# Two transformer blocks on one core: the turns of operands move into the product tiles, and TensorE no longer meets the other engines between stages

### What does this kernel compute?

```python
# first block, each layer i
h = rmsnorm(x, attn_norm[i]);  proj = h @ w_in[i]            # 13 splits
y_a = diff_attention(...)             # 4 heads x 2, keys masked by chunks of 64
y_b = stick_breaking_attention(...)   # log_sigmoid, reversed cumsum over keys, exp
y_c = dsa_attention(...)              # keys chosen: top 64 of an index score, then softmax
merged = gates[0]*(y_a @ w_br_a) + gates[1]*(y_b @ w_br_b) + gates[2]*(y_c @ w_br_c)
x = x + merged @ w_out[i]
x = x + jnp.square(jax.nn.relu(rmsnorm(x, mlp_norm[i]) @ w_up[i])) @ w_down[i]
x = x + jax.nn.sigmoid(rmsnorm(x, ple_norm[i]) @ w_ple_gate[i]) * (p[i] @ w_ple_proj[i])
# second block, each layer
proj = h @ w_in[layer]                # retention, hgrn2 scan, sliding window, three gates
y_a = (silu(rg) * rms_norm(retention(...))) @ ret_w_out
y_b = (silu(hg) * norm(hgrn2_scan(...))) @ hgrn_w_out
y_c = swa_with_sinks(...) @ swa_w_out
h = layer_norm(ALPHA*h + (sig(ga)*y_a + sig(gb)*y_b + sig(gc)*y_c) @ w_o)
h = layer_norm(ALPHA*h + (swiglu(h) if layer == 0 else moe_swiglu(h, top 2 of 8 experts)))
```

### Which lines change?

1. **No `turn` stages.** A turn is a record (`turned`: source, destination, banks, which banks wait for the source) that a product tile carries under `turns`: {tile: [(turn, banks, part)]}. PE does the transposes before the tile (part 0) or between its four k-rows (parts 1 to 3). ACT copies the turned banks at the start of that tile's step, ahead of splitting the tile two further on; DVE writes the low parts there. A source announces halves by the semaphore `source_ready`, and a tile waits for the low parts of the banks that it reads.
2. **No meeting for PE.** ACT and DVE still wait for each other at every stage. PE waits for both (`enter`) only ahead of the first tile that carries a turn in a stage, or ahead of the first work that reads what the stage before left. The first tile of `hgrn_scale` and the lead tiles of `pairs` come before that.
3. **First block, order.** The c columns past 4096 and part of the b columns move from the projection stage into `pairs` A, with the normalisation and rotation of c beside them; two tiles are held back to the end of `pairs` A, and the index scores stand inside these. The sums of the index scores and the eight top rounds go into the four stick passes: one round ahead of the wait for the cumulative matmuls, one behind the weights, in pass 0 the sums and round 0, in pass 3 rounds 5, 6 and 7. The `index` stage keeps the ties and two of the four gate tiles; the other two go to `pairs` C.
4. **Probabilities.** ACT copies both halves in one instruction of 768 columns; DVE's copy goes.
5. **MLP.** Its result is added in halves, the first after the last but one tile, the second after the last. The next turn's first half stands in the last down tile (part 2).
6. **Gate and embedding input.** Order: first half of the gate, projection (into MERGED), second half of the gate; the gate's tanh is multiplied in when the half is done.
7. **Layer norms** sit at the start of the product, MLP or router stage that reads them; statistics of the first half are taken earlier, and the last step releases halves.
8. **Scan.** In layer 1 the bounds (`bounds0` to `bounds2`) are computed beside an earlier product, and the forget gate's logarithm comes at step 5 instead of 7.
9. **DMAs on ACT's queue**: the embedding input is asked for at the start of the MLP instead of in the gate product; the norm rows at the first tile of w_o and of the MLP (or in the router stage); the router's weights at the start of the router stage; the bounds beside the earlier product.

Core of the diff:

```diff
-            eng.drain().then_inc(stage_done, 1)
-            eng.wait_ge(stage_done, barriers(n + 1))
...
+            def enter(n):
+                if n > entered[0]:
+                    pe.wait_ge(act_done, n)
+                    pe.wait_ge(dve_done, n)
+                    entered[0] = n
...
+            def step(st, p, n, inside={}):
+                at = {**inside}
+                for t, banks, part in turns_of(p, n):
+                    enter(st["n"])
+                    if part == 0:
+                        turn_banks(t, banks)
+                    else:
+                        at[part] = lambda t=t, banks=banks: turn_banks(t, banks)
+                parts = p["tiles"][n]["rows"] if at else 1
+                for part in range(parts):
+                    if part in at:
+                        at[part]()
+                    tile_step(p, n, part, parts)
...
+            def step(p, n):                      # ACT
+                turns(p, n)
+                if n == 0 and "load" in p:
+                    load_rows(p["load"])
+                ahead(p, n)
+                norm_squares(p, n)
+                norm_wait(p, n)
...
+            for st in stages:                    # ACT; DVE the same with act_done
+                act.wait_ge(dve_done, st["n"])
+                if st["kind"] in run:
+                    run[st["kind"]](st)
+                act.drain().then_inc(act_done, 1)
...
+        b_cols = product("copy", "w_in", l, 1536, 1536, lhs="HT", first=1536, layer=l, scaled=True,
+                         beside={0: "qk_gain c", 1: "index_squares", 2: "index_scale", 3: "index_rope", 4: "qk_rope0 c", 5: "qk_rope1 c"})
+        c_cols = product("copy", "w_in", l, 4096, 836, lhs="HT", first=4096, layer=l, scaled=True,
+                         beside={1: "qk_squares c", 2: "qk_sums c", 3: "qk_scale c"})
+        add("pairs", use="A", layer=l, lead=(1, 1), hold=2, sticks_need=b_cols["tiles"][3], parts=[c_cols, b_cols])
...
+        products(product("merge", "w_br_c", ..., turned=yc, source=True, turns={1: [(merged, [0, 1], 3)]}),
+                 product("resid", "w_out", ..., turned=merged, source=True,
+                         turns={0: [(merged, [2, 3], 3)], 3: [(x, [0, 1], 0)]}))
+        add("mlp", use="relu2", ..., turned=x, ple=l,
+            turns={0: [(x, [2, 3], 2)], len(up_down) - 1: [(xp, [0, 1], 2)]})
...
-                    v.tensor_copy(PT[:, 1], PS[:, 6, 0:384]).then_inc(probs_dve, 1)
-                    nc.scalar.activation(PT[:, 0], PS[:, 5, 0:384], ACT.Copy).then_inc(probs_act, 1)
+                    nc.scalar.activation(PT[:], PS[:, 5:7, 0:384], ACT.Copy).then_inc(probs_act, 1)
...
                     ahead(*fill[2 * n])                  # sticks, DVE
+                    if n == 0:
+                        index_sums(0)
+                        index_sums(1)
+                    else:
+                        index_top(2 * n - 1)
                     dve.drain()
                     dve.wait_ge(stick_later, m)
...
                 for n, tile in enumerate(st["tiles"]):   # mlp, DVE
+                    if n == len(st["tiles"]) - 1:
+                        add_half(0)
+                        if two:
+                            ln_stats(0)
+                    turns(st, n)
...
                 split_to(st["h0"] + len(st["tiles"]) + SPLIT - 1)
+                add_half(1)
```

More of the change, by code:

```diff
@@ L194, in schedule @@
-        add("turn", src="P", cols=[3072 + k * P for k in range(4)], dst="YT", chunks=4, gain=None)
-        products(product("merge", "w_br_c", l, 0, D, rows=4, lhs="YT", gate="G", first_branch=False))
-        add("turn", src="MERGED", dst="HT", chunks=KD, gain=None, half=True)
-        products(product("resid", "w_out", l, 0, D, lhs="HT", alpha=1.0))
-        add("turn", src="X", dst="HT", chunks=KD, gain=("mlp_norm", l))
-        add("mlp", use="relu2", norm=True, scaled=True, tiles=list(ffn_tiles(None, "w_up", "w_down", l, [(c, NB) for c in range(0, 4 * D, NB)], False)))
@@ new lines, in schedule @@
+        add("pairs", use="C", layer=l, lead=(0, 1), hold=1, parts=[
+            product("gate", "w_in", l, 4932 + 2 * D + NB, NB, lhs="HT", gate="G", first=NB, scaled=True),
+            product("merge", "w_br_a", l, 0, D, rows=4, lhs="YT", gate="MERGED", first_branch=True, turned=ab),
+            product("merge", "w_br_b", l, 0, D, rows=4, lhs="YT", chunk=4, gate="GB", first_branch=False, turned=ab,
+                    turns={1: [(yc, [0, 1], 1)]})])
+        merged = turned("MERGED", "HT", half=True)
@@ L208, in schedule @@
+        products(gate, product("copy", "w_ple_proj", l, 0, D, rows=2, lhs="YT", into="MERGED", turned=pt, gated=gate),
+                 product("ple_gate", "w_ple_gate", l, NB, NB, lhs="HT", first=NB, layer=l, scaled=True, source=l + 1 < DEPTH, **to_next))
+        first = {0: [(x, [2, 3], 3)]}
     for l in range(DEPTH):
-        add("turn", src="X", dst="HT", chunks=KD, gain=None)
-        products(product("copy", "w_in_2", l, 0, 3072, lhs="HT", first=0, layer=l,
-                         beside={4: "ret_rotary0", 7: "ret_rotary1"}))
+        x = turned("X", "HT")
@@ L216, in schedule @@
-        add("turn", src="S0", dst="YT", chunks=KD, gain=None)
-        products(product("merge", "ret_w_out_2", l, 0, D, lhs="YT", gate="MERGED", first_branch=True, layer=l,
+                 product("copy", "w_in_2", l, 4096, D, lhs="HT", first=0, layer=l, turns={3: [(y, ALL, 0)]},
+                         beside={0: "bounds0", 1: "bounds1", 2: "bounds2"}),
+                 product("merge", "ret_w_out_2", l, 0, D, lhs="YT", gate="MERGED", first_branch=True, layer=l, turned=y,
                          beside={n: f"forget{n}" for n in range(4)}),
@@ new lines, in schedule @@
+        y, ys = turned("YH", "YT"), turned("YS", "YT", waits=[0, 0, 0, 1])
+        add("pairs", use="W", layer=l, lead=(2, 0), ys=ys, parts=[
+            product("copy", "w_in_2", l, 7168 + NB, NB, lhs="HT", first=3072 + NB, layer=l, beside={0: "out_gate hgrn"},
+                    turns={1: [(y, ALL, 0)]}),
+            product("merge", "hgrn_w_out_2", l, 0, D, lhs="YT", gate="S0", first_branch=False, turned=y),
+            product("gate", "w_in_2", l, 8704 + 2 * D, D, lhs="HT", gate="GS")])
@@ L1123, in take @@
                 tile = p["tiles"][n]
[L1124 removed]
+                if not tile["last"] or p["use"] not in ("copy", "gate", "raw", "ple_gate"):
                     return
```

717 lines of the change are left out of this document (452 added, 265 removed).

### Where does the old version spend its time?

How to read it: one execution, slowest core, us unless ns; L and a number is a source line. 1 busy time by engine, 2 the same in 40 slices (tenths; PEclk the granted TensorE clock), 3 DMA queues, 4 the chain that set the end, 5 groups by cost and what they waited for, 6 DMA issues and landing times. The chain is left out here.

```text
span 3400.3 us, 38704 instructions
## 1 busy us (share of the span) xinstructions
PE 3146.2 (93%) x15042; PEld 2568.4 (76%) x15042; DVE 2309.1 (68%) x2133; ACT 1749.0 (51%) x1642; POOL 48.3 (1%) x28
## 2 busy tenths in 40 slices
PE   8798999989899799999898999997999999999998
PEld 6676787767688687777787886776778878877786
DVE  6666555767555556576545575765888888888887
ACT  4363444446344344444343444543667767767765
POOL 0000000100000000000000000000000000000000
PEclk9898999989899999999999999997999999999999
DMA  6333455523355454433554553334999999999997
GB/s 231 124 99 112 161 186 163 165 99 121 103 173 186 152 175 162 136 124 136 172 175 152 170 185 110 119 131 137 339 342 348 356 336 347 356 332 338 350 336 262
DMA packets 350948, 697.32 MB, mean 205 GB/s; under 512 B 12080, under 2 KB 17072, under 8 KB 350640
## 3 DMA queue, kind: packets, MB, share of 16 engines
q1 hardware_dynamic: 346448, 685.32, 58.8%
q10 hardware_dynamic: 4320, 9.50, 0.8%
HBM read 693.73 MB, written 1.05 MB: 204 GB/s over the span
## 5 line engine op out<-in xcount | busy, mean ns | idle before, releaser
L1378 DVE TENSOR_TENSOR weights_low<-weights_raw,weights_high 128x2048 fp32r<-128x2048 f32 x658 | 1489.9, 2269 | 575.8 <-ACT weights_high L1023 572.3
L1023 ACT ACTIVATE weights_high<-weights_raw 128x2048 fp32r<-128x2048 f32 x658 | 1247.4, 1898 | 647.2 <-PE banks L585 545.9
L583 PE MATMUL banks<-weights_high,h_transposed_high 128*128 128x512 f32 x2784 | 1120.1, 402 | 30.3 <-DVE weights_low L1378 17.7
L584 PE MATMUL banks<-weights_low,h_transposed_high 128*128 128x512 f32 x2784 | 1087.4, 391 | 0.0
L585 PE MATMUL banks<-weights_high,h_transposed_low 128*128 128x512 f32 x2784 | 1086.9, 390 | 0.0
L583 PEld LDWEIGHTS banks<-weights_high,h_transposed_high 128*128 128x128 f32 x2784 | 528.8, 190 | 167.4 <-issue 30.8
L584 PEld LDWEIGHTS banks<-weights_low,h_transposed_high 128*128 128x128 f32 x2784 | 528.8, 190 | 111.0 <-issue 8.6
L585 PEld LDWEIGHTS banks<-weights_high,h_transposed_low 128*128 128x128 f32 x2784 | 527.8, 190 | 110.9
L583 PE MATMUL banks<-weights_high,y_transposed_high 128*128 128x512 f32 x1096 | 438.4, 400 | 13.0 <-DVE y_transposed_low L1492 9.2
L584 PE MATMUL banks<-weights_low,y_transposed_high 128*128 128x512 f32 x1096 | 431.5, 394 | 0.0
L585 PE MATMUL banks<-weights_high,y_transposed_low 128*128 128x512 f32 x1096 | 431.1, 393 | 0.0
(11 more groups left out here) (307 smaller groups left out, 2106.8 us busy)
## 6 DMA issues: line engine op xcount, KB each, us to landing
weights_raw<-in_w_in_dram SPq DMA_DIRECT2D x152, 1024.0 KB, 5.0
weights_raw<-in_moe_w_gate_dram SPq DMA_DIRECT2D x114, 1024.0 KB, 6.5
weights_raw<-in_moe_w_up_dram SPq DMA_DIRECT2D x112, 1024.0 KB, 6.1
weights_raw<-in_moe_w_down_dram SPq DMA_DIRECT2D x112, 1024.0 KB, 6.2
weights_raw<-in_w_up_dram SPq DMA_DIRECT2D x32, 1024.0 KB, 5.6
weights_raw<-in_w_down_dram SPq DMA_DIRECT2D x32, 1024.0 KB, 5.0
weights_raw<-in_ffn_w_gate_dram SPq DMA_DIRECT2D x10, 1024.0 KB, 5.0
weights_raw<-in_ffn_w_up_dram SPq DMA_DIRECT2D x10, 1024.0 KB, 5.0
```

Source lines behind the costliest of these rows:

```text
L583: nc.tensor.matmul(out_of[t], lhs(0, k, t), high[:, k], start=begin, stop=False)
L584: nc.tensor.matmul(out_of[t], lhs(0, k, t), low[:, k], start=False, stop=False)
L1023: nc.scalar.activation(tile_view(WH, h % SPLIT, tile), tile_view(raw, h % RAW, tile), ACT.Copy).then_inc(high_ready, 1)
L1378: v.tensor_tensor(tile_view(WL, h % SPLIT, tile), tile_view(raw, h % RAW, tile), tile_view(WH, h % SPLIT, tile).bitcast(F32), ALU.subtract ...
```

### How fast was the old version?

| | us |
|---|---|
| three runs | 3399.86, 3400.55, 3403.33; median 3400.55 |
| profiled execution, its own time | 3402.11 |
| span of its instructions | 3400.3 |
| PE busy | 3146.2 of the span (93%) |
| DVE, ACT busy | 2309.1, 1749.0 |
| mean granted TensorE clock | 0.963 |

### What happened to the run time?

Run time went down by 3.0%.

The changed kernel takes 3294.36 us (median of four runs, 3291.29 to 3298.91) against 3400.51 us before (3399.86 to 3403.33); the ratio is 0.9697 with a 95% interval of 0.9683 to 0.9711. The forecast was 3302, with 3265 to 3346 as its range. The profiled execution of the changed kernel took 3292.81 us, 109.3 less than the profiled one before, where the sum said 98.2 (before the 1.6 us that lead to the median).

What follows compares the result with a forecast made beforehand. TensorE, busy 93%, was taken as the bound, with gains only from keeping it fed between products before 2360 us. Terms by place summed to 98.2 us: 3402.1 - 98.2 - 1.6 = 3302.3 us, range 3265 to 3346.

Steps and rivals of the forecast that it cites:

- the ring: First block, first projection's end to w_out's end: VectorE sets the first stick matmul, 18.5 us earlier; 30 us in layer 0.
- The loss behind the MLP: First block, out of the MLP: VectorE's second-half addition stands behind a low part; 4.3 us wait, 2.8 lost, twice.
- The turn of MERGED: First block, before w_out's end: a 1.9 us wait stays where the second half of MERGED is added.
- into layer 1: Entry to the first block's layer 1: wait 4.4 us instead of 4.73, 1.2 more at tile 0; 1 us lost.
- Rival (d): The 36 turns inside tiles delay the next tile's split, 4.2 us each if uncovered: slower, 3452 us; chance 0.03.
- Rival (c): VectorE has no slack in the ring; selection and ropes only move the wait, no gain there: 3351 us; chance 0.07.
- rival (a): The clock falls after every wait left, 1.7 us at some 20 places: 34 us more, 3336 us; chance 0.20.
- The rings: First block, both layers: 30 us in layer 0 and 27 in layer 1, less 4 held back per layer: 49 us.
- rival (b): VectorE keeps up in the ring; held-back 8, clock's 12 and half of 12 us stick waits come too: 3276; chance 0.15.
- Pairs C to w_out: End of the ring: turns inside tiles and fewer meetings save 8.5 us a layer, with three waits left.
- Second block: Fewer meetings and turns around retention, scan and pairs W: 12.6 us in layer 0, 21.8 in layer 1.
- Layer norm behind the gated MLP: Second block, after the MLP: earlier statistics, one meeting fewer and a shorter addition save 5.0 us with clock loss.

Runs made afterwards that it cites:

- e4: Changed kernel without the rotation of the second token tile of branch c's queries and keys (left out, not moved): 3295.96 us.
- e5: Changed kernel with TensorE again waiting at the start of every stage until VectorE and ScalarE have left the one before: 3335.14 us.
- e8: Changed kernel with TensorE asking for the stage meeting at the turn inside a tile, not ahead of that tile, in product stages: 3277.82 us.
- e2: Changed kernel with late meeting, and VectorE adding the second half before a later tile's low part at the end of dense MLPs: 3274.90 us.
- e1: Changed kernel with VectorE multiplying the scan's output by its gate before writing a weight tile's low part: 3283.52 us.
- e3: Changed kernel with all eight top-64 selection rounds back at the start of the index stage, none beside the stick passes: 3305.98 us.
- The four undone parts: Changed kernel with one part undone each: meetings back 3335.14, projection behind both gate halves 3308.01, selection back 3305.98, turns ahead of tiles 3306.29 us.

### Why was the prediction right, and where it was not?

**Right.** VectorE, not the meeting, sets the end in the ring: first stick matmul forecast at 159, measured 159.20; waits of 1.6, 1.9 and 3.8 forecast, 1.44, 0.88 and 2.89 measured; e4 shows that VectorE holds that matmul. The meeting has its share all the same: with the meetings back (e5) that matmul comes at 168.0, of which 1.0 arose before the first meeting, so 7.8 of the 18.4 us return. The loss behind the MLP was forecast at 4.3 us with its cause and measured at 3.96; e8 and e2 show the cause. The turn of MERGED was forecast at 1.9 and measured at 1.86; into layer 1 4.4 and 4.02; the scan's sums start without a wait. Rival (d), splits late behind turns in tiles, does not show: TensorE waits for low parts of weights 18.8 us in all, 7.1 of it at the very start and the rest inside the expert loop. It was a fair worry about strict queues all the same: e1 and e2 each gain by moving one low part behind the instruction that TensorE needed. Rival (c) falls with e3 and with the ring's gain. Of rival (a) one sign came: behind the waits of 1.86 us at MERGED the clock fell in both layers (0.83 in 300 to 310); behind the stick waits of 1.27 to 1.58 it stayed at 1.00 (163 to 223), and the total shows that it did not fall everywhere.

**Where luck came in.** The rings gave 74.9 us, forecast were 48 (49 less 1 into layer 1): that is what rival (b) added, 26 more, though not by all its terms. The waits in the sticks stayed, the clock was half paid. Had the second block come as forecast, the total would have been some 21 us lower, nearer to (b)'s 3276 than to 3302. That the sum landed 8 us from the forecast is luck: two errors cancelled.

**Ring, too small by 27 us.** In layer 0 the walk up to the scores of pairs C was forecast to bring 27.7 us before the clock; the scores then end at 246.5 where 248.0 was forecast, clock included: 29.2. The step that failed is that one more round "and the sums or the normalisation of branch a (2.8) make the next logarithms 0.7, 1.4 and 1.3 later": they are 0, 0.3 and 0 later. That is 3.1 us, the shorter waits before sticks and index 1.7, and of the 6 us charged for the clock about half was paid. Pairs C to w_out then gave 8.9 where 8.5 was forecast; that 8.5 doesn't follow from the terms beside it, since 14.1 less 2.6 of waits and 1.0 of copies is 10.5. The 4 us a layer held back because "VectorE's walk has no cushion" were simply not due. Layer 1 repeats the waits of layer 0 (2.89, 1.27, 1.58, 1.27, 3.08, 1.86) and gave about as much, where the prediction had lowered it by 3.

**Second block, too large by 21 us.** The step that failed is "pairs W starts without turn and meeting (5.5 lost in 1497.6 to 1512, 1.3 left": that turn is the one of the scan's output, and it kept 4.73 us twice and low clock behind it (0.81 in 1403 to 1421). The walk overlooked that the stage meeting on ScalarE and a weight tile's low part stand ahead of the gate. From the scan's last tile to w_o the two layers gave 1.6 and 2.4 us where 7.4 each were forecast, 10.8 short; e1 takes 6.2 and 5.6 off at these places. The turns of pairs W's output and of MERGED, in the same stretch, gave most of the 5.2 forecast (4.5 in layer 0 from the first of these turns on). The rest is smaller. Entering retention still waits 0.88 us for ScalarE's end of stage, twice. Behind the scan's decay matmuls the granted clock fell (0.76 in 1327 to 1334, where before 1414 to 1421 had 1.00); the heads took 51.3 us in place of 49.8. In layer 1 a wait of 1.51 us is new (1905.19): the low parts of the turned operand stand behind a reciprocal of 6.55 us for the bounds, which the prediction had moved at no cost.

**Layer norm behind the gated MLP, 2.9 and not 5.0.** The term counted a shorter addition but not that a low part of 2.27 us stays in front of it and starts later, behind the statistics that were moved ahead. From the timeline of VectorE after the change:

```profile
1745.00 1.29 DVE L2180 BATCH_NORM_STATS2 bn_stats<-x_residual 128x6 f32<-128x512 f32 x2
1746.21 2.27 DVE L1546 TENSOR_TENSOR weights_low<-weights_raw,weights_high 128x2048 fp32r<-128x2048 f32 x1
1748.40 1.28 DVE L2222 SCALAR_TENSOR_TENSOR x_residual<-x_residual,banks 128x512 f32<-128x512 f32 x2
```

The tile ends at 1746.14: the low part starts 0.07 us behind its end, where it started 0.68 ahead of it before the change (1834.59 for a tile that ends at 1835.27). e2 brings the wait from 9.62 to 7.44 by moving that low part.

**Two readings of the trace before.** The 815 matmuls in 177.0 us are 751 of 512 columns and 64 transposes, so 0.227 us is the interval of the wide ones and doesn't rest on missing records. And of the six places shown for a stage's first transposes the last, 2047.63, is the scan's cumulative sum (L785).

**What stays open.** The four undone parts cost 38.3, 12.4, 9.2 and 8.6, together 68.5 of 109.3 us. The rest (halved norms and additions, the embedding's turn under its gate, the forget chain) was not tried apart, and the parts need not add. The readings by the first expert tile rest on one profiled execution a run.

### What carries over to other kernels?

When a meeting is taken away, walk each engine's queue from the instruction that TensorE will wait for next, and put that instruction ahead of work that is only needed two tiles later. Ask for a meeting where its result is used, not at the head of the tile. A total that comes out right may hide two errors: keep the ledger by place, and check each term.

### What was not expected of the hardware?

Waits of equal length were followed by different granted clocks in two executions: 0.83 and 0.66 around one of 3.1 us, 0.83 and 1.00 around one of 1.87. Behind the waits of 1.27 to 1.58 us in the stick passes the clock stayed at 1.00 (163 to 223 us). So a microsecond saved at one wait could not be counted on until the sum of all had been seen: in code that was the same in both, the clock moved one run against the other by 2 to 3 us.
